# Moving the next group's projections beside the expert search, with the weight buffer cut in half pieces

## The chip, the cores and the metric

The kernel runs on one core of a Trainium2 chip. The metric is the device time of one execution in microseconds (us). The core has a matrix engine (PE; its weight loads are listed as PEld), a vector engine (DVE), a scalar engine (ACT), GpSimd (POOL), a sync engine (SP) that here only starts transfers, and 16 DMA engines. Each engine runs its own instruction list in order; engines meet only through semaphores.

## The reference

One encoder layer over 1024 tokens of width 1024, all in float32.

```
h = rmsnorm(x)
q_sb,k_sb,v_sb, q_ca,k_ca,v_ca, gate_sb, gate_ca = split(h @ w_in)
o_sb = stick_breaking_attention(q_sb, k_sb, v_sb)      # 8 heads x 64, causal
o_ca = chunked_rel_attention(q_ca, k_ca, v_ca, bias)   # 8 heads, own chunk + 8 before
m = sigmoid(gate_sb) * (o_sb @ w_sb_proj) + sigmoid(gate_ca) * (o_ca @ w_ca_proj)
x = x + m @ w_out
h2 = rmsnorm(x)
scores = (h2 @ w_query) . sub_keys        # 8 heads x 2 halves x 128 keys
16 best of each half -> 256 sums -> 16 best experts per head, g = softmax
x = x + sum over the 128 experts of a token: g * gelu(u_e . h2) * v_e
y = rmsnorm(x)
```

Each token picks 8 x 16 = 128 experts of 16384; every expert has a row of 4 KB in `peer_u` and one in `peer_v`. So 2 x 1024 x 128 rows of 4 KB are gathered, 1074 MB.

## The kernel before

Tokens are 8 blocks of 128. Two programs are interleaved on every engine.

**Retrieval** is a loop over slots: slot k handles, for the 128 tokens of a block, one of their 128 experts (1024 slots in all). POOL issues one gather of 128 rows of `peer_u` (L599), DVE multiplies them with h2 and sums (L1333), and 48 slots later (`LAG`) POOL gathers the rows of `peer_v` for the slot (L609) and PE adds the weighted rows, four slots at a time (L888). There are 8 row buffers for u and 8 for v. POOL issues a u gather and a v gather in turn, in order: a v gather that waits for PE to free its buffers (`v_free`) also holds the u gathers behind it. Every 32 slots SP stores the expert weights and loads them back turned (L520, L524) and waits for the store in between.

**The front** computes everything up to the chosen experts, in four groups of two blocks. A group is a list of ticks in six stages: P (normalise x, transpose, project q, k, v: six pieces of `w_in`), SB (stick-breaking attention), CA (chunk attention), GM (gates, the two branch projections and their sum: four pieces of `w_in`, four half-size ones of `w_sb_proj` and `w_ca_proj`), X (two pieces of `w_out`, residual, norm), Q (four pieces of `w_query`, key scores, and the search on DVE in 20 steps per 128 tokens and quarter of the heads). A weight piece is 1024 x 512 floats, 2 MB. The weights do not stay in SBUF, so each group loads all of them again.

`tick_plan` lays the ticks on the slots: 235 ticks of group 0 run before slot 0, the rest of group 0 at two ticks a slot, and groups 1 to 3 at one pace in which a tick of P, SB, GM and X weighs 2 and one of CA and Q weighs 1. `merge` then makes each engine's list from it:

```python
def merge(front, retrieve):
    before, counts = tick_plan()
    for _ in range(before):
        next(front)
    for k in range(NSLOT + LAG + 16):
        retrieve(k)
        for _ in range(counts[k]):
            next(front)
```

By that plan the stages stand beside these slots (ticks in brackets):

| stage | group 1 | group 2 | group 3 |
|---|---|---|---|
| P | 70 to 116 (56) | 303 to 350 (56) | 551 to 598 (56) |
| SB | 116 to 149 (39) | 350 to 396 (55) | 598 to 657 (71) |
| CA | 149 to 171 (52) | 396 to 418 (52) | 657 to 679 (52) |
| GM | 171 to 215 (52) | 418 to 462 (52) | 679 to 723 (52) |
| X | 215 to 232 (21) | 462 to 479 (21) | 723 to 740 (21) |
| Q | 232 to 303 (170) | 479 to 551 (170) | 740 to 812 (170) |

Q of group 0 has slots 0 to 70; slots 812 to 1023 have no front beside them.

The weight buffer `w_ring` has two places of one piece. SP loads piece k as soon as piece k-2 has been used up (`load_piece`, L376), so a piece is asked for one piece ahead. In CA a step (one head of one block, 16 per group) has three ticks: PE computes the scores (L740) and transposes the probabilities of the step before (L749) at tick 0; DVE adds the bias (L1171) and ACT takes the exponential (L967) and then the transposed probabilities of the step before (L981) at tick 1; DVE inverts the sum (L1176), ACT scales (L973) and PE multiplies the step before with v (L764) at tick 2.

## Time and profile before

| | |
|---|---|
| median of 3 runs | 3731.13 us (3713.32 to 3739.5) |
| profiled execution | 3747.7 us, span of its records 3746.0 us |
| PE, DVE, POOL, ACT busy | 67%, 54%, 60%, 15% of the span |
| moved | 1294.16 MB, mean 345 GB/s |
| gathered rows / other transfers | 1077.31 MB (74.6% of the 16 engines' span) / 214.99 MB (16.1%) |

The profile has the busy time of each engine, the rate of the DMA engines in any stretch, the waits of each engine with what ended them, and the time from the issue of a transfer to its landing. A stretch in which the DMA engines move as much as anywhere is one in which they set the pace; one in which they move less is paced by something else.

### The profile page before, as it was taken

The page shows a single profiled execution, that of the slowest core. Times are in us where ns is not written, and L with a number is a line of the kernel's source. Part 1 is how long each engine was busy: PE and PEld are TensorE (multiplying, and loading weights), DVE is VectorE, ACT ScalarE, POOL GpSimd, SP SyncE. Part 2 cuts the span into 40 slices and gives each one's busy share as a digit, 9 for nine tenths or more (in the row PEclk, how much of TensorE's full clock was granted, in tenths as well). Part 3 has the DMA queues.
Part 4 walks back from the last instruction along what each step waited for, and adds up shares of the span by engine and source line. Part 5 has one row for each costly group of instructions (what it writes and reads, how often), then busy time and mean ns, then how long its engine had stood idle before and what let it go on. Part 6 is the DMA issues. An engine that isn't in the chain of part 4 may idle for free.

```text
span 3746.0 us, 29138 instructions
## 1 busy us (share of the span) xinstructions
PE 2493.0 (67%) x9744; PEld 1119.8 (30%) x9744; DVE 2010.4 (54%) x4900; ACT 568.6 (15%) x1179; POOL 2237.7 (60%) x2076
## 2 busy tenths in 40 slices
PE   7888447688676567988776567997876653333334
PEld 5543214343222234444222134444322220000000
DVE  0102994464348963754448973674334995445440
ACT  1221010133011010433101110343201100000000
POOL 1000477675567775764666775685466767777774
PEclk9689778887888788987887778897787875566655
DMA  6224799998999999996999999998799999999997
GB/s 220 75 85 168 254 361 394 389 395 305 382 384 399 403 387 390 388 347 244 373 397 395 402 379 406 371 354 320 275 364 405 403 329 379 408 408 409 407 405 259
DMA packets 447734, 1294.16 MB, mean 345 GB/s; under 512 B 81040, under 2 KB 95384, under 8 KB 447456
## 3 DMA queue, kind: packets, MB, share of 16 engines
q0 software_dynamic: 295712, 1077.31, 74.6%
q1 hardware_dynamic: 151872, 214.99, 16.1%
q8 instruction: 77, 1.26, 0.1%
q14 instruction: 73, 0.60, 0.0%
HBM read 1274.03 MB, written 21.26 MB: 346 GB/s over the span
## 4 chain that ended last, share of the span: by engine, by line
PE 30%; DMA 25%; POOL 24%; issue 11%; DVE 8%; ACT 2%; SPq 0%; POOLq 0%; ACTq 0%; DVEq 0%
POOL v_rows L609 13%; POOL u_rows L599 11%; DMA v_rows<-in_peer_v,index_turned 10%; PE front L655 10%; DMA w_ring<-in_w_in 7%; PE sums L888 7%; DVE u_rows L1333 3%; DMA v_dram<-v_stage 2%; PE front L764 2%; PE front L696 2%; DMA wts_dram<-expert_wts 2%; PE front L724 2%; PE front L707 2%; PE front L644 2%; PE front L740 2%
## 5 line engine op out<-in xcount | busy, mean ns | idle before, releaser
L1333 DVE CUSTOM_DVE_ANT_0 u_rows<-u_rows,h 128x1024 f32<-128x1024 f32 x1024 | 1244.2, 1220 | 830.9 <-DMA u_rows<-in_peer_u,index_all 830.7
L609 POOL DMA_INDIRECT v_rows<-in_peer_v,index_turned x1024 | 1130.8, 1104 | 753.7 <-PE sums L888 474.4
L599 POOL DMA_INDIRECT u_rows<-in_peer_u,index_all x1024 | 1097.2, 1072 | 713.6 <-DVE index_all L1273 341.2
L888 PE MATMUL sums<-v_rows,expert_wts_spread 128*32 128x512 f32 x4096 | 721.0, 839 | 796.3 <-DMA v_rows<-in_peer_v,index_turned 796.0
L655 PE MATMUL front<-w_ring,hT 128*128 128x512 f32 x1280 | 622.4, 640 | 135.3 <-DMA w_ring<-in_w_in 135.3
L888 PEld LDWEIGHTS sums<-v_rows,expert_wts_spread 128*32 128x32 f32 x4096 | 133.1, 136 | 1261.4 <-DMA v_rows<-in_peer_v,index_turned 845.2
L655 PEld LDWEIGHTS front<-w_ring,hT 128*128 128x128 f32 x1280 | 255.8, 207 | 510.0 <-issue 364.3
L644 PE MATMUL front<-hT,w_ring 128*128 128x256 f32 x1024 | 235.1, 390 | 12.4 <-DMA w_ring<-in_w_in 9.5
L644 PEld LDWEIGHTS front<-hT,w_ring 128*128 128x128 f32 x1024 | 197.9, 195 | 64.3 <-issue 26.4
L907 ACT ACT_TABLE_LOAD x75 | 96.2, 1283 | 434.2 <-DVE dots L1333 170.0
L1171 DVE CUSTOM_DVE_ANT_0 ca_prob<-front,ca_bias 128x640 f32<-128x640 f32 (+4 forms) x64 | 42.1, 658 | 187.2 <-PE front L740 119.4
L764 PE MATMUL front<-ca_probT,ca_v 128*64 128x128 f32 x480 | 95.8, 362 | 68.0 <-ACT ca_probT L981 68.0
L1139 DVE TENSOR_SCALAR sb_soft<-front 128x256 f32<-128x256 f32 (+1 forms) x160 | 62.5, 390 | 142.2 <-PE front L699 121.6
L655 PE MATMUL front<-w_ring,mT 128*128 128x512 f32 x256 | 119.1, 622 | 7.3 <-issue 6.6
L696 PE MATMUL front<-head_queriesT,sb_k 64*128 64x256 f32 (+1 forms) x320 | 113.1, 436 | 9.6 <-DMA sb_k<-kT_dram 6.9
L670 PE MATMUL front<-w_ring,oT 128*128 128x512 f32 x256 | 114.3, 595 | 0.0
L1184 DVE TENSOR_TENSOR gates<-gates,front 128x512 f32<-128x512 f32 x32 | 22.0, 686 | 166.5 <-PE front L670 166.5
L707 PE MATMUL front<-sb_soft,neg_suffix 128*128 128x256 f32 (+1 forms) x320 | 107.5, 420 | 2.2 <-DVE sb_soft L1145 2.2
L764 PEld LDWEIGHTS front<-ca_probT,ca_v 128*64 128x64 f32 x480 | 73.7, 183 | 98.3 <-ACT ca_probT L981 85.7
L724 PE MATMUL front<-sb_wts,sb_v 128*64 128x256 f32 (+1 forms) x320 | 100.8, 407 | 3.0 <-ACT oT L960 3.0
L793 PE MATMUL front<-ident,query 128*128 128x128 f32 x128 | 25.1, 328 | 110.4 <-ACT query L1017 110.4
L740 PE MATMUL front<-ca_k,head_queriesT 64*128 64x512 f32 (+3 forms) x192 | 92.5, 624 | 0.6 <-DMA ca_v<-v_dram 0.6
(121 smaller groups left out, 2083.2 us busy)
## 6 DMA issues: line engine op xcount, KB each, us to landing
w_ring<-in_w_in SPq DMA_DIRECT2D x40, 2048.0 KB, 19.0
w_ring<-in_peer_w_query SPq DMA_DIRECT2D x16, 2048.0 KB, 19.3
w_ring<-in_w_out SPq DMA_DIRECT2D x8, 2048.0 KB, 19.0
u_rows<-in_peer_u,index_all POOLq DMA_INDIRECT x1024, 8.5
v_rows<-in_peer_v,index_turned POOLq DMA_INDIRECT x1024
ca_bias<-bias_dram SPq DMA_DIRECT2D x32, 320.0 KB, 6.2
w_ring<-in_w_sb_proj SPq DMA_DIRECT2D x8, 1024.0 KB, 11.9
w_ring<-in_w_ca_proj SPq DMA_DIRECT2D x8, 1024.0 KB, 17.4
```

What stands on the lines that cost most here:

```text
L599: pool.indirect_dma_start(u_rows[:, n % RU, :], None, expert_u[0], bass.IndirectOffsetOnAxis(idx[:, chunk, n % GE:n % GE + 1], 0)).then_in ...
L609: pool.indirect_dma_start(v_rows[:, n % RV, :], None, expert_v[0], bass.IndirectOffsetOnAxis(idx4[:, chunk, j, at:at + 1], 0)).then_inc(v_ ...
L644: mm = nc.tensor.matmul(front[:, bank, tile * T:(tile + 1) * T], ring[:, slot, c, cols], hT[:, c, :], start=(c == 0), stop=(c == NC - 1))
L655: mm = nc.tensor.matmul(front[:, bank, :], lhsT[:, c, u * P:(u + 1) * P], ring[:, slot, c, :], start=(c == 0), stop=(c == NC - 1))
L670: mm = nc.tensor.matmul(front[:, bank, :], oT[:, PAIRS * s + c, u * P:(u + 1) * P], ring[:, slot, c, :], start=(c == 0), stop=(c == PAIRS ...
L696: mm = nc.tensor.matmul(z[:, c0:T], sb_k[pair % 2][head, j * P:(j + 1) * P], qkT[head, pair, c0:T], start=True, stop=True)
L707: mm = nc.tensor.matmul(z[:, c0:T], neg_suffix[:, :], soft[:, n % SB_ZSLOTS, c0:], start=False, stop=True, skip_group_check=True)
L724: mm = nc.tensor.matmul(front[head, 5, c0:T], sb_v[pair % 2][:, j, head], sbw[:, n % SB_WSLOTS, c0:], start=(j == GB * gi + 1), stop=(j == ...
L740: mm = nc.tensor.matmul(front[:, 2 * (n % 2) + part, 0:b - a], queries, ca_k[pair % 2][head, first * P + a:first * P + b], start=True, sto ...
L764: mm = nc.tensor.matmul(front[head, 4 + pair % 2, qb * P:(qb + 1) * P], ca_v[pair % 2][:, first + k, head], probT[:, k, :], start=(k == 0) ...
L888: mm = nc.tensor.matmul(sums[j * GE:(j + 1) * GE, a, :], wx[:, chunk % 2, at, j, :], v_rows[:, m % RV, a * HALF:(a + 1) * HALF], start=fir ...
L1333: nc.vector.tensor_tensor_reduce(row, row, h2[:, b % (2 * GB), :], 1.0, 0.0, ALU.mult, ALU.add, dots[:, c % 2, n % GE:n % GE + 1]).then_in ...
```

## The change

- **Order.** P of group g+1 no longer stands ahead of SB of that group but beside Q of group g: its 56 ticks are dealt out evenly over the 170 ticks of Q (`in_order`). Both write different parts of the scratch arena: the search buffers move up to KB 16 to 26, which `queryT`, `scores`, `cand` and `hot` now partly share, and the transposed h2 gets the place of x1 (`h2T`), so it is written after x1 has been stored.
- **Weights.** `w_ring` has four places of half a piece (1 MB); a branch piece fills one. In GM all four go round; beside Q two serve P and two serve `w_query`; in X two serve `w_out`. A half is loaded when the use before it in its place is over (`LOADS`).
- **Ticks.** P, GM and X steps become smaller (2 row groups a tick, half by half). The CA step is spread: transposing at tick 1, exponential and taking at tick 2, scaling at tick 0 of the next step, the product with v at tick 1 two steps on. CA has 55 ticks, X 22.
- **Pace.** `tick_plan` weighs ticks by stage: 0.9 for SB, GM and X, 0.65 for CA, 0.66 for Q with P. 239 ticks run before slot 0.

```diff
+def in_order(project, attend, search):
+    yield from project(0)
+    for gi in range(NG):
+        yield from attend(gi)
+        beside = project(gi + 1) if gi + 1 < NG else None
+        passed, ticks = 0, q_ticks(gi)
+        for t, _ in enumerate(search(gi)):
+            while beside and passed < p_ticks(gi + 1) * (t + 1) // ticks:
+                next(beside)
+                passed += 1
+            yield
...
+def ring_plan():
+    uses = [[] for _ in range(SLOTS)]
+    for gi in range(NG):
+        for i in range(GATE):
+            for e in range(2):
+                uses[(2 * i + e) % SLOTS if gi == 0 else e].append((gi, i, e))
+        n = 0
+        for i in range(GATE, WO):
+            for e in range(1 if is_branch(i) else 2):
+                uses[n % SLOTS].append((gi, i, e))
+                n += 1
+        for i in range(WO, PIECES):
+            for e in range(2):
+                uses[e].append((gi, i, e))
+        for g in range(QG):
+            for e in range(2):
+                uses[2 + e].append((gi, PIECES + g, e))
+    return {use: (slot, n, of[n - 1] if n else None) for slot, of in enumerate(uses) for n, use in enumerate(of)}
...
+def released_at(gi, i, e):
+    if i >= PIECES:
+        return gi, "search", Q_EVERY * (blocks(gi) * (i - PIECES + 1) - 1) + 4
...
+def stage_costs(gi):
+    wide = blocks(gi) == GB
+    unit = 0.9 if wide else 0.5
+    return [unit] * sb_ticks(gi) + [0.65] * ca_ticks(gi) + [unit] * (merge_ticks(gi) + x_ticks(gi))
...
-        ring = sb("w_ring", [P, 2, NC, HALF])
+        ring = sb("w_ring", [P, SLOTS, HC, HALF])
...
-                for t in range(CA_TICKS):
+                for t in range(ca_ticks(gi)):
                     n = t // CA_EVERY
-                    if t % CA_EVERY == 0 and n < CA_STEPS:
+                    if t % CA_EVERY == 0 and n < ca_steps(gi):
                         ca_scores(gi, n)
-                    if t % CA_EVERY == 0 and 0 <= n - 1 < CA_STEPS:
+                    if t % CA_EVERY == 1 and 0 <= n - 1 < ca_steps(gi):
                         ca_turn(gi, n - 1)
-                    if t % CA_EVERY == 2 and 0 <= n - 1 < CA_STEPS:
-                        ca_values(gi, n - 1)
+                    if t % CA_EVERY == 1 and 0 <= n - 2 < ca_steps(gi):
+                        ca_values(gi, n - 2)
```

By the new plan the stages stand beside these slots:

| stage | group 1 | group 2 | group 3 |
|---|---|---|---|
| SB | 89 to 122 | 330 to 377 | 584 to 646 |
| CA | 122 to 157 | 377 to 412 | 646 to 680 |
| GM | 157 to 202 | 412 to 457 | 680 to 726 |
| X | 202 to 221 | 457 to 476 | 726 to 744 |
| Q, with P of the next group | 221 to 330 | 476 to 584 | 744 to 852 (no P) |

Q of group 0 with P of group 1 has slots 0 to 89; slots 852 to 1023 have no front beside them.

Three places show the move. PE in CA of group 2, before (scores, transposes of the step before, row products of retrieval, product with v of the step before):

```order
L740 MATMUL front<-ca_k_64,head_queriesT 128x512
L740 MATMUL front<-ca_k_64,head_queriesT 128x128
L749 MATMUL front<-ident,ca_prob 128x128 x5
L888 MATMUL sums<-v_rows,expert_wts_spread 32x512 x8
L764 MATMUL front<-ca_probT,ca_v_66 64x128 x5
L740 MATMUL front<-ca_k_64,head_queriesT 128x512
L740 MATMUL front<-ca_k_64,head_queriesT 128x128
L749 MATMUL front<-ident,ca_prob 128x128 x5
L764 MATMUL front<-ca_probT,ca_v_66 64x128 x5
```

and in the changed kernel (L931 scores, L940 transposes, L955 product with v, L1081 row products):

```order
L940 MATMUL front<-ident,ca_prob 128x128 x5
L955 MATMUL front<-ca_probT,ca_v_67 64x128 x5
L1081 MATMUL sums<-v_rows,expert_wts_spread 32x512 x8
L931 MATMUL front<-ca_k_65,head_queriesT 128x512
L931 MATMUL front<-ca_k_65,head_queriesT 128x128
L940 MATMUL front<-ident,ca_prob 128x128 x5
L955 MATMUL front<-ca_probT,ca_v_67 64x128 x5
```

The order of kinds is alike, but the product with v is now that of two steps before, and the row products stand between a step's last product and the next scores.

SP in Q of group 2, in the changed kernel (L527 loads a half piece, L665 and L667 are the store of the chosen indices and its turned load, L675 and L679 those of the expert weights, L586 stores k):

```order
L527 DMA w_ring<-in_peer_w_query 128x4x512 x2
L665 DMA idx_dram<-index_all 128x32
L667 DMA index_turned<-idx_dram 128x4x8
L527 DMA w_ring<-in_w_in 128x4x512 x2
L665 DMA idx_dram<-index_all 128x32
L667 DMA index_turned<-idx_dram 128x4x8
L527 DMA w_ring<-in_w_in 128x4x512
L675 DMA wts_dram<-expert_wts 128x32
L679 DMA expert_wts_turned<-wts_dram 128x4x8
L586 DMA kT_dram<-k_stage 128x2x256
L527 DMA w_ring<-in_peer_w_query 128x4x512 x2
```

The weight halves of both stages and the stores of k and v share SP's list with the two round trips, for which SP waits. Before, only `w_query` pieces stood there, one per two searches.

SP at the end of GM and in X of group 2, in the changed kernel (L642 loads x for the residual, L540 the next group's x, L651 stores x1):

```order
L527 DMA w_ring<-in_w_out 128x4x512 x2
L675 DMA wts_dram<-expert_wts 128x32
L679 DMA expert_wts_turned<-wts_dram 128x4x8
L527 DMA w_ring<-in_peer_w_query 128x4x512 x2
L642 DMA x_52<-in_x 128x1024 x2
L540 DMA xb<-in_x 128x1024 x2
L527 DMA w_ring<-in_w_out 128x4x512 x2
L527 DMA w_ring<-in_w_in 128x4x512
L651 DMA x_dram<-x_52 128x1024
```

The two halves of the second `w_out` piece now stand behind four loads of x.

## Rows read from the trace of the kernel before

**Rows 1.** Busy time, granted clock, DMA share and rate by stretch of the run.
```profile
core 0: us, PE busy (x) PEld busy (x) DVE busy (x) ACT busy (x) POOL busy (x), PEclk, DMA share, GB/s
0.00:379.00 379.00, 317.11 (x936) 180.58 (x937) 56.95 (x192) 69.82 (x170) 13.24 (x32) 0.85 0.40 137
379.00:563.00 184.00, 77.89 (x242) 35.51 (x240) 181.02 (x574) 21.23 (x38) 107.56 (x96) 0.71 0.88 311
563.00:816.00 253.00, 202.78 (x932) 110.50 (x932) 130.05 (x266) 48.40 (x118) 175.13 (x156) 0.90 1.01 391
816.00:905.00 89.00, 63.61 (x264) 30.34 (x264) 37.93 (x93) 32.08 (x69) 52.19 (x50) 0.70 0.90 340
905.00:1062.00 157.00, 119.14 (x398) 47.02 (x396) 65.34 (x108) 16.36 (x24) 91.36 (x86) 0.87 0.94 357
1062.00:1343.00 281.00, 173.54 (x664) 63.32 (x668) 225.93 (x683) 34.48 (x57) 200.47 (x178) 0.80 1.03 401
1343.00:1645.00 302.00, 253.22 (x1120) 134.07 (x1112) 167.37 (x348) 70.27 (x172) 208.93 (x181) 0.89 0.99 378
1645.00:1759.00 114.00, 83.48 (x372) 49.31 (x369) 41.04 (x95) 36.72 (x67) 50.03 (x51) 0.70 0.74 270
1759.00:1910.00 151.00, 116.40 (x403) 45.51 (x400) 65.70 (x107) 17.35 (x25) 94.69 (x88) 0.90 0.99 371
1910.00:2193.00 283.00, 169.62 (x664) 62.86 (x668) 226.52 (x686) 34.73 (x57) 200.31 (x179) 0.79 1.03 400
2193.00:2540.00 347.00, 297.54 (x1304) 154.88 (x1296) 201.30 (x422) 88.11 (x220) 240.00 (x209) 0.90 0.98 373
2540.00:2652.00 112.00, 83.95 (x354) 50.22 (x355) 40.64 (x94) 39.12 (x69) 50.52 (x51) 0.67 0.77 286
2652.00:2813.00 161.00, 121.83 (x408) 49.29 (x406) 65.39 (x107) 16.34 (x23) 92.54 (x85) 0.85 0.91 344
2813.00:3102.00 289.00, 176.84 (x672) 66.99 (x672) 227.49 (x688) 31.28 (x51) 198.73 (x181) 0.77 1.00 378
3102.00:3650.00 548.00, 189.28 (x832) 31.54 (x832) 272.55 (x442) 9.40 (x16) 419.90 (x419) 0.59 1.02 404
3650.00:3746.00 96.00, 46.82 (x208) 7.82 (x208) 5.14 (x7) 2.95 (x5) 42.11 (x45) 0.57 0.75 263
```

**Rows 2.** Waits from 379 to 563: engine, line, waited for, total us, times, longest.
```profile
POOL u_rows L599 <- DVE dots L1333: 59.1, 39, 2.3
```

**Rows 3.** Waits from 2540 to 2652 (CA of group 3).
```profile
ACT ca_prob L967 <- DVE ca_neg_top L1171: 65.7, 15, 7.3
POOL v_rows L609 <- PE sums L888: 46.2, 5, 16.3
```

**Rows 4.** Page, groups by line: retrieval's products on PE.
```profile
L888 PE MATMUL sums<-v_rows,expert_wts_spread 128*32 128x512 f32 x4096 | 721.0, 839 | 796.3 <-DMA v_rows<-in_peer_v,index_turned 796.0
```

**Rows 5.** Waits from 905 to 1062 (GM of group 1).
```profile
POOL v_rows L609 <- PE sums L888: 41.2, 5, 12.6
PE front L655 <- DMA w_ring<-in_w_in: 29.6, 3, 10.4
```

**Rows 6.** DMA issues: destination, source, queue, count, KB each, median us to landing.
```profile
w_ring<-in_w_in SPq DMA_DIRECT2D x40, 2048.0 KB, 19.0
w_ring<-in_peer_w_query SPq DMA_DIRECT2D x16, 2048.0 KB, 19.3
w_ring<-in_w_sb_proj SPq DMA_DIRECT2D x8, 1024.0 KB, 11.9
w_ring<-in_w_ca_proj SPq DMA_DIRECT2D x8, 1024.0 KB, 17.4
x<-in_x SPq DMA_DIRECT2D x8, 512.0 KB, 24.2
```

**Rows 7.** The same for all loads of the weight buffer together.
```profile
DMA to landing us min/median/max: 4.9/18.8/28.7
```

**Rows 8.** Waits on SP's list, whole run.
```profile
SPq L512 <- DMA idx_dram<-index_all: 290.2, 32, 21.2
SPq L524 <- DMA wts_dram<-expert_wts: 259.7, 32, 22.4
```

More of the change, by code:

```diff
@@ new lines, in sb_adds_before, with ca_steps, ca_before, piece_ticks @@
+def sb_adds_before(gi, n):
+    groups = sum(sb_steps(g) - 2 * PAIRS for g in range(gi))
+    return groups + sum(sb_step(gi, k)[2] > 0 for k in range(n))
+def ca_steps(gi):
+    return PAIRS * blocks(gi) * 2
+def ca_before(gi):
+    return PAIRS * 2 * first_block(gi)
+def piece_ticks(gi, i):
+    return 2 * units_of(gi, i) if is_branch(i) else 4 * units_of(gi, i)
+def piece_at(gi, i):
+    first = 0 if i < GATE else GATE if i < WO else WO
+    return (P_UNITS_AT if i < GATE else 0) + sum(piece_ticks(gi, n) for n in range(first, i))
@@ new lines, with loads_at @@
+RING = ring_plan()
+def released_at(gi, i, e):
+    if i >= PIECES:
+        return gi, "search", Q_EVERY * (blocks(gi) * (i - PIECES + 1) - 1) + 4
+    stage = "project" if i < GATE else "merge" if i < WO else "add"
+    if e == 0 and not is_branch(i):
+        return gi, stage, piece_at(gi, i) + 2 * units_of(gi, i)
+    return gi, stage, unit_done(gi, i, units_of(gi, i) - 1)
+def loads_at():
+    found = {}
+    for use in sorted(RING):
+        before = RING[use][2]
+        if before is not None:
+            found.setdefault(released_at(*before), []).append(use)
+    return found
@@ L439, in sp_front @@
[L439 to L450 removed]
+                b0, nb = GROUPS[gi]
@@ L544, in _ @@
             sp.dma_start(gf[:, :], norm_final.rearrange("(a d) -> a d", a=1).to_broadcast([P, D])).then_inc(gf_in, 16)
-            def all_groups():
-                for gi in GROUPS:
-                    yield from sp_front(gi)
-            merge(all_groups(), slot)
+            merge(in_order(project, attend, search), slot)
             sp.wait_ge(y_stored, 16 * NB)
@@ L660, in branch_half @@
-            def branch_half(gi, i, u, half):
-                slot, bank = (PIECES * gi + i) % 2, u
-                s = (i - 6) % 4 // 2
-                if half == 0:
+                for c in range(HC):
+                    mm = nc.tensor.matmul(front[:, bank, tile * width:(tile + 1) * width], ring[:, slot, c, cols], hT[:, HC * e + c, 0:width],
+                                          start=(e == 0 and tile == 0 and c == 0), stop=(e == 1 and c == HC - 1), skip_group_check=True)
+                if tile == 1:
+                    if e == 1:
+                        mm.then_inc(unit_full, 1)
+                    elif u == 1:
+                        mm.then_inc(half_used, 1)
@@ new lines, in rows_tick @@
+            def rows_tick(gi, i, t, lhsT):
+                units = blocks(gi)
+                e, u, part = t // (2 * units), t // 2 % units, t % 2
+                bank = unit_index(gi, i, u) % 2
+                slot = RING[gi, i, e][0]
+                if e == 0 and part == 0:
+                    begin_unit(gi, i, u)
+                if u == 0 and part == 0:
+                    half_in(gi, i, e)
+                for c in (2 * part, 2 * part + 1):
+                    mm = nc.tensor.matmul(front[:, bank, :], lhsT[:, HC * e + c, u * P:(u + 1) * P], ring[:, slot, c, :],
+                                          start=(e == 0 and c == 0), stop=(e == 1 and c == HC - 1))
+                if part == 1:
+                    if e == 1:
+                        mm.then_inc(unit_full, 1)
+                    elif u == units - 1:
+                        mm.then_inc(half_used, 1)
@@ L890, in slot @@
                 mm.then_inc(v_free, 1)
-            def all_groups():
-                for gi in GROUPS:
-                    yield from pe_front(gi)
             pe.wait_ge(filled, 7)
-            merge(all_groups(), slot)
+            merge(in_order(project, attend, search), slot)
         @block.scalar
```

886 lines of the change are left out of this document (469 added, 417 removed).

## The prediction, made before the changed kernel was run

> **What bounds the kernel now.** I read first the rates by stretch [rows 1]. The cuts are the stages of the plan, at the slots' own times: 379 is slot 0, 563 the start of P of group 1; CA of groups 1 to 3 is 816 to 905, 1645 to 1759 and 2540 to 2652, GM the stretch after each, 3102 the end of the front. With no front beside it retrieval moves 404 GB/s over 548 us, and X with Q reaches 400 and 401. That is the ceiling that this kernel shows. Where a stretch is at it, the DMA engines set the pace, and neither PE (0.35 to 0.86 busy) nor DVE matters. So I keep the account in time lost against 404 GB/s: length x (1 - rate/404).
>
> | stretch | lost us |
> |---|---|
> | 0 to 379, no retrieval yet | 250 |
> | 379 to 563, first search | 42 |
> | CA of groups 1, 2, 3 | 14 + 38 + 33 = 85 |
> | GM of groups 1, 2, 3 | 18 + 12 + 24 = 54 |
> | P with SB (253, 302, 347 us) | 8 + 19 + 27 = 54 |
> | X with Q (281, 283, 289 us) | 2 + 3 + 19 = 24 |
> | last 96 us | 34 |
>
> These make 543 us, and 3746 - 543 = 3203 us is 1294 MB at 404 GB/s. The change moves the same rows and the same weights, so it can gain only by lowering this list.
>
> **First search.** DVE is busy 181 of 184 us and POOL waits 59 us for its dots [rows 1, 2]: two ticks of search a slot are more than DVE can do. The new plan has 139 ticks on 89 slots, 1.56 a slot, and the weights of P now travel here too. DVE work falls from 2.6 us a slot (181/70) to about 1.3 for the dot and (181 - 70 x 1.3)/139 x 1.56 = 1.0 for the search, some 2.4 us with P's norms, against 89 slots of 1.05 MB plus some 19 MB of weights and stores = 112 MB, 278 us or 3.1 us a slot. It becomes a transfer-bound stretch. Lost: 42 now, between 0 (at the ceiling) and 42; I take 12, nearer the rate that X with Q holds.
>
> **CA.** 16 steps take 112 us in group 3, 7.0 a step, at 286 GB/s. ACT waits 66 us for DVE's biased scores, and POOL 46 us for PE to free v buffers [rows 1, 3]: a step's chain is longer than the 22 slots need. Two things change. First, 34 or 35 slots now stand here. If a step stayed at 7.0 us, the stretch would be 112 us plus 12 slots of 0.70 us on PE (721/1024) [rows 4] = 120 us and would move 32 + 12.6 = 44.6 MB, worth 110 us: 10 lost instead of 33. The same for group 2 gives 122 us for 43.4 MB (107 us), 15 lost; group 1 comes to its ceiling. So even the old chain leaves about 25 of 85. Second, the scaling and the product with v are taken one tick or one step later, which can only shorten it. Ends 0 and 85; I take 25, as the switches between stages stay.
>
> **GM.** PE stands still 30 us in three waits for weights, and POOL 41 us for PE [rows 1, 5]. A 2 MB gate piece lands in 19 us, but only a branch piece's worth of PE work covers it. With four half places a half is asked for three halves ahead, 12 ticks = 10 slots = 34 us, against 12 to 17 us for 1 MB [rows 6]. The supply is enough too: 12 MB in 149 us (45 slots of rows, 12.6 MB of weights and 1 to 2 MB of x are 60 MB). Lost between 0 and 54; I take 25, since PE is busy 0.75 of the stage in any case.
>
> **X gets a cost.** The halves of the second `w_out` piece are asked for when those of the first are used up, 4 ticks = 3.5 slots = 12 us ahead, and now stand behind four 512 KB loads of x, which land in 24 us [rows 6]. Before, the whole piece was asked for 8 ticks ahead. PE may stop twice per group by up to 12 us. While it stops, rows already asked for still land, so I lose 7 us per group, 20 in all; ends 0 and 3 x 24 = 72.
>
> **Q with P.** A `w_query` piece is now asked for at tick 24 of 40, 16 ticks = 10 slots = 31 us ahead, before one whole piece (56 ticks). It lands in 19 us, at worst 29 [rows 6, 7]. Ahead of it SP can be held by the round trips of indices and weights, mean 9 and 8 us, at worst 21 and 22 [rows 8]. 19 + 9 = 28 is in time; the worst pairs are late. P's halves have 12 ticks, 24 us, for 12 to 17. Q's 24 lost become 30. P's own share moves here, SB stays a chain of PE (0.86 busy over P and SB of group 3): the 54 stay. The last 34 stay.
>
> **Before slot 0.** 239 ticks for 235: at 379/235 = 1.6 us a tick, 6 us more, with the first 10 ticks of P beside the search; the looser CA steps may give that back. I take 0, ends -10 and +15.
>
> **Sum.** 250 + 12 + 25 + 25 + 20 + 54 + 30 + 34 = 450 for 543: 93 us less. The profiled execution took 3747.7, 1.7 more than its span; 3747.7 - 93 = 3655. The median of the runs is 16.6 below it, so the forecast for the median is 3638 us, 2.5% faster.
>
> Two rules of the Trainium skill speak against this, both from "DMA: Bandwidth & Descriptors". Its Specifications name about 358 GB/s as the HBM limit of one core. The trace does not agree: 404 GB/s over 548 us. By that limit the middle of the run, at 370, would be at its bound already and only the first search could gain, some 30 us. Its "Anatomy of one DMA" gives each transfer a fixed cost of about 2 us beside its bytes, so an estimate from it charges 64 further weight transfers up to 128 us if none overlap.
>
> **Rivals.**
>
> *No change, 3716 us.* Halving a load does not halve its landing: 1 MB takes 11.9 to 17.4 us, 2 MB 19.0 [rows 6]. If halves land one after the other, not side by side, GM's twelve need 12 x 14.6 = 175 us where the stage wants 149: 26 us more in each of three stages, 78 in all, 3638 + 78. For it: one hardware queue serves them all. Against: in GM now 2 MB arrive per 19 us, and P's weights came beside the rows at 391 GB/s in 563 to 816 [rows 1]. A middle that cannot move more than its present 370 GB/s would end in the same band, at 3731 - 30 = 3701; the 404 of the tail speaks against it, and it has 0.02 of this outcome's chance. The page's two figures would both be seen here.
>
> *Better, 3568 us.* CA, GM and X lose nothing: 25 + 25 + 20 = 70 us less. For it: X and Q show that full rate beside PE and DVE work is possible. Against: SB, GM and CA all have chains of their own.
>
> *Slower, 3775 us.* One mechanism in Q: the `w_query` halves come late. With SP held 21 us and a landing of 29 us [rows 7, 8] a pair takes 50 us for 31 available, 19 late, at 12 changes 228 us of PE standing. In GM of group 1 30 us of such waits went with 18 lost [rows 1, 5], so 0.6 of it is lost: 137 us, 3638 + 137. PE's list is in order, so the row products and through them POOL stand behind the wait. It cancels the gain of 93 from 93/(12 x 0.6) = 13 us late on average. Against: these are the worst values of 32 or 72 loads, and a starved row stream should leave its rate to the weights.
>
> **How the numbers follow.** Forecast 0.54, no change 0.18, better 0.15, slower 0.13. One per cent (37 us) is about what this kernel's runs can tell from no change: their spread is 26 us. Faster than 3694: nearly all of the first, all of the better, a little of the second: 0.71. Within 1%, 3694 to 3768: most of the second and the edge of the others, 0.16. Slower 0.13. The range is 3565 to 3750: it takes in the better case and the no-change case, and leaves out most of the slower one and a corner below.
>
> **What would show it.** Right: slot 0 still near 379; the search of group 0 at 390 GB/s or more with DVE no longer full; CA above 370 GB/s at 110 to 120 us; no weight wait of PE over 5 us in GM; the front ends at slot 852 near 3115 and the tail's slots still take 2.6 us. Wrong: PE waiting for `w_ring` in X by over 12 us at a time (X mis-sized), or in Q at every 40th tick (the slower rival); waits of PE in GM with halves landing after 25 us (no change); CA steps still at 7 us with lost time (CA mis-sized); a first slot after 395 us (the start).

## The result: 4.6% faster, and more than the range allowed

The changed kernel takes 3553.9 us (median of 4 runs, 3544.7 to 3570.9) beside 3728.6 us before (4 runs): a ratio of 0.9539, 95% interval 0.9486 to 0.9593, so it is faster. The forecast was 3638 us with a range of 3565 to 3750, so the sign was right and the size was not: 175 us came where 93 were forecast, and the time lies 11 us below the range.

The profile after, cut at its own stages (slot 0 at 377, SB of group 1 from 615, then CA, GM, X and the search with P beside it), answers to [rows 1]:

```profile
core 0: us, PE busy (x) PEld busy (x) DVE busy (x) ACT busy (x) POOL busy (x), PEclk, DMA share, GB/s
0.00:377.00 377.00, 323.95 (x993) 188.63 (x994) 61.06 (x199) 72.93 (x176) 16.90 (x36) 0.86 0.43 143
377.00:615.00 238.00, 166.00 (x604) 90.19 (x602) 203.87 (x613) 24.35 (x43) 149.49 (x131) 0.84 1.01 377
615.00:721.00 106.00, 89.18 (x399) 44.30 (x398) 68.32 (x164) 38.54 (x103) 77.01 (x65) 0.89 0.95 354
721.00:822.00 101.00, 68.51 (x336) 28.90 (x337) 54.45 (x121) 33.59 (x70) 77.89 (x72) 0.80 1.03 407
822.00:968.00 146.00, 119.30 (x396) 45.16 (x394) 67.49 (x109) 17.05 (x24) 98.42 (x93) 0.91 1.03 404
968.00:1040.00 72.00, 48.33 (x160) 17.64 (x161) 28.69 (x47) 5.20 (x8) 40.90 (x38) 0.79 1.03 406
1040.00:1392.00 352.00, 245.51 (x998) 116.59 (x996) 253.85 (x731) 42.85 (x69) 245.37 (x219) 0.85 1.02 395
...
2206.00:2390.00 184.00, 172.17 (x784) 82.49 (x776) 138.30 (x321) 77.14 (x202) 144.19 (x120) 0.97 1.00 381
2390.00:2491.00 101.00, 78.04 (x414) 43.81 (x415) 55.24 (x118) 40.51 (x69) 73.64 (x69) 0.80 1.03 405
2491.00:2647.00 156.00, 126.26 (x425) 47.59 (x422) 69.02 (x110) 16.35 (x23) 103.81 (x98) 0.92 1.03 399
2647.00:2703.00 56.00, 39.30 (x128) 14.49 (x128) 27.06 (x44) 5.68 (x9) 35.70 (x33) 0.82 1.03 407
2703.00:3016.00 313.00, 161.83 (x668) 53.69 (x672) 249.07 (x723) 31.90 (x49) 237.14 (x215) 0.72 1.01 387
3016.00:3473.00 457.00, 154.70 (x688) 25.85 (x680) 219.75 (x357) 6.44 (x11) 352.34 (x343) 0.60 1.01 396
3473.00:3569.00 96.00, 36.47 (x208) 6.73 (x208) 5.36 (x7) 2.95 (x5) 42.16 (x45) 0.73 0.75 268
```

CA, GM and X stand at 399 to 407 GB/s, the ceiling of 404 itself, where CA had been at 270 to 340 and GM at 344 to 371 [rows 1]. CA takes 101 to 104 us for 34 or 35 slots, where 22 slots took 89 to 114. The bytes are the same, by the page's line on transfers:

```profile
DMA packets 448759, 1294.17 MB, mean 363 GB/s; under 512 B 82064, under 2 KB 96408, under 8 KB 448480
```

and the page's list of issues (columns as in [rows 6]) has the weights in halves:

```profile
w_ring<-in_w_in SPq DMA_DIRECT2D x80, 1024.0 KB, 12.9
w_ring<-in_peer_w_query SPq DMA_DIRECT2D x32, 1024.0 KB, 18.8
w_ring<-in_w_out SPq DMA_DIRECT2D x16, 1024.0 KB, 12.1
```

PE no longer waits for weights in GM at all; in X its longest wait for them is 2.8 us in group 1, 4.2 in group 2 and 3.3 in group 3, once each:

```profile
PE front L817 <- DMA w_ring<-in_w_out: 2.8, 1, 2.8
PE front L817 <- DMA w_ring<-in_w_out: 4.2, 1, 4.2
```

So the account of the prediction, us lost against 404 GB/s, can be drawn up again (length x (1 - rate/404) over every stretch; "search" is Q of groups 1 to 3, after with P beside it):

| | before | forecast | after |
|---|---|---|---|
| before slot 0 | 250 | 250 | 244 |
| first search | 42 | 12 | 16 |
| CA | 85 | 25 | 0 |
| GM | 54 | 25 | 2 |
| X | 0 | 20 | -1 |
| P and SB | 54 | 54 | 36 |
| search | 23 | 30 | 29 |
| tail and last 96 us | 35 | 34 | 41 |
| sum | 543 | 450 | 366 |

(The forecast counted X's zero in its line for X with Q.) As the bytes are the same, the 177 us by which the span fell are the difference of the two sums: CA 85, GM 52, first search 26, P and SB 18, and the small entries together -4. A second profile of the changed kernel (after_again, below) sums to 352 us, with 26 for P and SB instead of 36, so a difference of some 10 us in one entry, or 15 in a sum, can be that of the execution.

### The profile page after: what moved, and what is told of

Its sections match the earlier page's. It is cut to its first block, busy times and chain, and to the rows that moved or that the text cites. A ratio compares the mean times of both kernels' runs of the same rounds, so it can differ in the third digit from the quotient of the medians.

```text
span 3569.2 us, 29209 instructions
## 1 busy us (share of the span) xinstructions
PE 2447.8 (69%) x9744; PEld 1091.2 (31%) x9744; DVE 2009.3 (56%) x4900; ACT 577.0 (16%) x1182; POOL 2262.9 (63%) x2076
## 4 chain that ended last, share of the span: by engine, by line
POOL 34%; DMA 28%; PE 22%; issue 12%; DVE 3%; ACT 1%; SPq 0%; POOLq 0%; ACTq 0%; DVEq 0%
POOL v_rows L762 18%; DMA v_rows<-in_peer_v,index_turned 17%; POOL u_rows L752 16%; PE sums L1081 7%; PE front L817 4%; DMA idx_dram<-index_all 3%; DMA w_ring<-in_w_in 3%; PE front L798 2%; DMA u_rows<-in_peer_u,index_all 2%; PE front L885 1%; PE front L915 1%; PE front L858 1%; PE front L897 1%; PE front L931 1%; DVE u_rows L1540 1%
## 5 line engine op out<-in xcount | busy, mean ns | idle before, releaser
L752 POOL DMA_INDIRECT u_rows<-in_peer_u,index_all x1024 | 1109.3, 1083 | 682.8 <-DVE index_all L1474 333.9
L762 POOL DMA_INDIRECT v_rows<-in_peer_v,index_turned x1024 | 1143.9, 1117 | 581.0 <-PE sums L1081 296.7
L1081 PE MATMUL sums<-v_rows,expert_wts_spread 128*32 128x512 f32 x4096 | 724.6, 843 | 902.3 <-DMA v_rows<-in_peer_v,index_turned 896.5
L1081 PEld LDWEIGHTS sums<-v_rows,expert_wts_spread 128*32 128x32 f32 x4096 | 133.0, 135 | 1354.2 <-DMA v_rows<-in_peer_v,index_turned 962.7
L817 PE MATMUL front<-w_ring,hT 128*128 128x512 f32 x768 | 359.7, 617 | 21.3 <-DMA w_ring<-in_w_in 21.3
L798 PE MATMUL front<-hT,w_ring 128*128 128x256 f32 x1024 | 249.9, 398 | 11.7 <-DMA w_ring<-in_w_in 10.3
L858 PE MATMUL front<-w_ring,h2T 128*128 128x512 f32 x512 | 246.2, 625 | 0.0
L817 PEld LDWEIGHTS front<-w_ring,hT 128*128 128x128 f32 x768 | 146.8, 198 | 231.4 <-issue 204.9
L858 PEld LDWEIGHTS front<-w_ring,h2T 128*128 128x128 f32 x512 | 101.4, 204 | 143.6 <-issue 141.9
L931 PE MATMUL front<-ca_k,head_queriesT 64*128 64x512 f32 (+3 forms) x192 | 82.5, 546 | 39.6 <-ACT ca_probT L1173 35.2
L1147 ACT ACTIVATE sb_wts<-front 128x256 f32<-128x256 f32 (+1 forms) x160 | 57.6, 361 | 193.1 <-PE front L901 162.6
L1344 DVE TENSOR_TENSOR sb_soft<-front,sb_soft 128x256 f32<-128x256 f32 (+1 forms) x160 | 63.1, 395 | 43.6 <-ACT sb_soft L1137 43.3
## 6 DMA issues: line engine op xcount, KB each, us to landing
w_ring<-in_w_out SPq DMA_DIRECT2D x16, 1024.0 KB, 12.1
```

Source lines behind the costliest of these rows:

```text
L752: pool.indirect_dma_start(u_rows[:, n % RU, :], None, expert_u[0], bass.IndirectOffsetOnAxis(idx[:, chunk, n % GE:n % GE + 1], 0)).then_in ...
L762: pool.indirect_dma_start(v_rows[:, n % RV, :], None, expert_v[0], bass.IndirectOffsetOnAxis(idx4[:, chunk, j, at:at + 1], 0)).then_inc(v_ ...
L798: mm = nc.tensor.matmul(front[:, bank, tile * width:(tile + 1) * width], ring[:, slot, c, cols], hT[:, HC * e + c, 0:width], start=(e == 0 ...
L817: mm = nc.tensor.matmul(front[:, bank, :], lhsT[:, HC * e + c, u * P:(u + 1) * P], ring[:, slot, c, :], start=(e == 0 and c == 0), stop=(e ...
L858: mm = nc.tensor.matmul(front[:, 4, :], h2T[:, i, c, :], ring[:, slot, c % HC, :], start=(c == 0), stop=(c == NC - 1))
L931: mm = nc.tensor.matmul(front[:, 2 * (n % 2) + part, 0:b - a], queries, ca_k[pair % 2][head, first * P + a:first * P + b], start=True, sto ...
```

## The experiments

Each kernel is timed against the kernel before, in interleaved rounds on one chip. The kernel before read 3729 to 3752 us at the median beside them, so ratios are compared rather than times. The account of each kernel's own profile is at the end of this section.

**CA: slots or chain?** The change does two things to CA at once. Five kernels take them apart. b_pace gives the kernel before 35 slots in CA and takes them from the other stages (a second line of its edit, not shown, ends the front 4 slots earlier):

```diff
-    return [(P_TICKS, 2), (sb_ticks(gi), 2), (CA_TICKS, 1), (GM_TICKS, 2), (X_TICKS, 2), (Q_TICKS, 1)]
+    return [(P_TICKS, 19), (sb_ticks(gi), 19), (CA_TICKS, 16), (GM_TICKS, 19), (X_TICKS, 19), (Q_TICKS, 9)]
```

> The kernel before, with the pace of its stages alone changed: chunk attention (CA) stands beside 35 slots instead of 22, the other stages beside 2 to 5 fewer each; order, weight buffer and ticks are as before. Theory A (CA lost time because 22 slots are too few for its chain of 7 us a step): CA takes about 120 us at over 360 GB/s, the 85 us lost in the three CA stretches fall to about 25, the total falls by about 50 to 3680 us. Theory B (the step's chain itself is what costs, and only its new order removes it): the CA stretch grows with its slots to 140 us, the total stays within 15 us of 3730.

Measured: 3681.8 us, ratio 0.9859 (0.9804 to 0.9915). b_ca_order gives the kernel before the new order of the step and keeps 23 slots:

```diff
-                    if t % CA_EVERY == 0 and 0 <= n - 1 < CA_STEPS:
+                    if t % CA_EVERY == 1 and 0 <= n - 1 < CA_STEPS:
                         ca_turn(gi, n - 1)
-                    if t % CA_EVERY == 2 and 0 <= n - 1 < CA_STEPS:
-                        ca_values(gi, n - 1)
+                    if t % CA_EVERY == 1 and 0 <= n - 2 < CA_STEPS:
+                        ca_values(gi, n - 2)
...
-                    if t % CA_EVERY == 1 and n < CA_STEPS:
+                    if t % CA_EVERY == 2 and n < CA_STEPS:
                         ca_exp(gi, n)
-                    if t % CA_EVERY == 2 and n < CA_STEPS:
-                        ca_scale(gi, n)
+                    if t % CA_EVERY == 0 and 0 <= n - 1 < CA_STEPS:
+                        ca_scale(gi, n - 1)
...
```

> The kernel before, with the new order of the CA step alone (transposes at tick 1, exponential and taking at tick 2, scaling at tick 0 of the next step, product with v two steps on); CA keeps 23 slots. Theory B: a step falls from 7.0 us to about 5.5, CA from 112 to 90 us, the total by about 50 to 3680 us. Theory A: a step gains less than 0.5 us, the total stays within 20 us of 3730.

Measured: 3654.2 us, ratio 0.9774 (0.9706 to 0.9842). b_both has the two together:

> The kernel before with both parts of CA: the new order of the step and 35 slots. The order alone left 31 us lost in CA, the slots alone 9, both together should leave 0: CA at 400 GB/s and more. As the other stages give up slots, Q and P lose some of it. If the two parts only overlap, the total is near that of the order alone, 3645 to 3655; if they added up it would be 3737 - 56 - 83 = 3598.

Measured: 3671.6 us, ratio 0.9795 (0.9769 to 0.9821), above the 3645 to 3655 expected. The other way round, a_old_ca puts the old order into the changed kernel (the diff above, reversed), and a_ca22 takes the slots away (`[0.65] * ca_ticks(gi)` becomes `[0.41] * ca_ticks(gi)`):

> The changed kernel with the old order of the CA step, all else (35 slots for CA, merged projections, half pieces) as changed. Theory A: the stretch holds its ceiling, a step is hidden under its 2.1 slots, total within 15 us of 3554. Theory B: steps go back to 7 us and more, CA takes 120 us instead of 101 to 105, three times 17 us: about 3605.

> The changed kernel with the new order of the CA step, but CA beside 23 or 24 slots; the 11 freed slots go to the other stages. Theory A: CA moves under 330 GB/s again and loses 15 to 30 us in each group, and the slots taken up elsewhere are moved at the ceiling: about 3554 + 60 = 3615. Theory B: the new order keeps a step under 5 us, which 23 slots cover but for some 5 us a group: about 3570.

Measured: a_old_ca 3599.4 us, 0.9656 (0.9598 to 0.9715); a_ca22 3589.1 us, 0.96 (0.9544 to 0.9657). In the kernel before either part alone removes most of CA's lost 85 us: 9 are left with the slots, 31 with the order, 1 with both. The two parts overlap there. In the changed kernel CA needs both: with the old order it loses 27 us, with 23 or 24 slots 26. By the ratios the old order costs 1.2% of the whole (about 44 us, near the 3605 of theory B) and the missing slots 0.6% (about 23 us, with intervals that overlap). CA of group 3, in b_pace, b_ca_order, b_both, a_old_ca and a_ca22 in turn:

```profile
2492.00:2599.00 107.00, 81.32 (x430) 44.44 (x433) 57.73 (x122) 40.39 (x71) 73.00 (x70) 0.82 1.00 385
```
```profile
2499.00:2586.00 87.00, 66.92 (x364) 39.67 (x360) 40.92 (x94) 40.37 (x69) 52.85 (x50) 0.84 0.91 354
```
```profile
2486.00:2590.00 104.00, 82.22 (x450) 44.95 (x450) 56.86 (x120) 42.52 (x72) 78.01 (x73) 0.84 1.02 403
```
```profile
2389.00:2503.00 114.00, 84.83 (x414) 47.34 (x415) 54.99 (x117) 39.26 (x69) 65.23 (x67) 0.76 0.94 356
```
```profile
2433.00:2518.00 85.00, 65.13 (x358) 39.33 (x359) 41.60 (x96) 38.98 (x68) 50.70 (x48) 0.84 0.92 352
```

Two things are to be seen beside [rows 1]. The old 112 us for 22 slots become 87 us for 23 by the order alone. And the granted clock of PE in the stretch, 0.67 before, is 0.82 or more in the first three, so PE's busy time for the same work falls: 354 products took 84 us before, 364 take 67 us in b_ca_order. The products of single steps in the kernel before (CA of group 2), and in b_ca_order (CA of group 3; start, us, line, count; in brackets the wait before them):

```profile
1689.19 1.31 PE L764 MATMUL front<-ca_probT,ca_v 128*64 128x128 f32 x10 [1.86 <-ACT ca_probT L981]
1690.42 1.34 PE L740 MATMUL front<-ca_k,head_queriesT 64*128 64x512 f32 x4
1691.70 0.77 PE L749 MATMUL front<-ident,ca_prob 128*128 128x128 f32 x5
1694.23 2.21 PE L764 MATMUL front<-ca_probT,ca_v 128*64 128x128 f32 x10 [1.77 <-ACT ca_probT L981]
1696.38 2.50 PE L740 MATMUL front<-ca_k,head_queriesT 64*128 64x512 f32 x4
1698.80 1.33 PE L749 MATMUL front<-ident,ca_prob 128*128 128x128 f32 x5
1701.34 2.40 PE L764 MATMUL front<-ca_probT,ca_v 128*64 128x128 f32 x10 [1.21 <-ACT ca_probT L981]
```
```profile
2532.52 1.34 PE L740 MATMUL front<-ca_k,head_queriesT 64*128 64x512 f32 x4 [0.85 <-ACT ca_probT L981]
2533.80 0.77 PE L749 MATMUL front<-ident,ca_prob 128*128 128x128 f32 x5
2534.49 1.31 PE L764 MATMUL front<-ca_probT,ca_v 128*64 128x128 f32 x10
2536.65 1.34 PE L740 MATMUL front<-ca_k,head_queriesT 64*128 64x512 f32 x4 [0.85 <-ACT ca_probT L981]
```

The kernel before has steps of both speeds, side by side: scores, transposes and products with v of 1.34, 0.77 and 1.31 us in one step, of 2.50, 1.33 and 2.40 in the next. The factor is nearly two, as between the clock's two levels, 1.2 and 2.4 GHz, and the granted clock of that slow step (1696 to 1701) is 0.50. Of the 14 groups of scores that its trace shows in CA of group 3, eight took 2.50 us; in b_ca_order it is two of 15. The waits change less. In the steps shown of the kernel before PE waits 1.2 to 1.9 us for ACT before the products with v, in CA of group 3 18 us in all; in b_ca_order it waits 0.85 us before a step's scores, 10 us in all, until ACT has copied the transposed probabilities of two steps before. A step without row products is 4.1 us from scores to scores there and 5.1 with them (2536.65 to 2541.71), for a mean of 7.0 before. CA of group 1 is the exception: its clock stayed at 0.72 (0.70 before), and it lost 14.5 us with the new order as it had lost 14.1 without. The new order gained where the clock came back, in groups 2 and 3; how much of the gain is the shorter wait and how much the clock, no run separates.

b_both also shows that it matters where the slots come from. Its CA loses nothing, and yet it is no faster than the order alone: the slots for CA came out of Q and P, which lost 20 and 13 us more. In the old sequence a slot given to CA is taken from another stage.

**GM: which property of the ring?** a_coarse keeps the half transfers but asks for a gate piece's halves only when the gate piece before is wholly used, in fixed places:

```diff
-                uses[n % SLOTS].append((gi, i, e))
-                n += 1
+                uses[2 if is_branch(i) else e].append((gi, i, e))
...
-    if e == 0 and not is_branch(i):
+    if e == 0 and not is_branch(i) and stage != "merge":
...
```

> The changed kernel with the weight buffer in GM used as before: the gate pieces always take places 0 and 1, the branch pieces place 2, and both halves of a gate piece are asked for only when the gate piece before is wholly used up, so 4 ticks ahead. Theory C (the half pieces in a ring are what took away GM's lost time): PE stops about 7 to 10 us at each of three gate pieces again, GM falls from 404 to about 370 GB/s, 12 to 15 us lost in each of three groups, total near 3554 + 42 = 3596. Theory D (GM gained from its pace, and the waits for weights cost nothing while rows are under way): GM stays within 3 us per group, total within 12 us of 3554.

Measured: 3570.6 us, ratio 0.9538 (0.9459 to 0.9617), the changed kernel's own, though the interval is wide; by the profile GM loses 2 us, as there. PE does stop for gate weights again, 32 us in the three groups, and nothing is lost by it. So the three halves of notice, on which the prediction's GM step rested, are worth nothing here. a_wait_both adds one wait to a_coarse:

```diff
+                    if GATE <= i < WO and e == 0:
+                        half_in(gi, i, 1)
```

> The kernel a_coarse with one wait more: in GM, PE starts a gate piece only when both of its halves have landed, as with a whole piece. a_coarse held 402 to 403 GB/s in GM with gate pieces asked for only 4 ticks ahead. Theory G (what took GM's lost time away is that PE can start on the half that lands first): 7 us stops come back, GM loses 10 us or more a group, total about 35 us over a_coarse, near 3605. Theory H (GM's lost time went with the steadier pace, and short stops cost nothing): GM stays within 3 us a group, total as a_coarse, 3570.

Measured: 3589.7 us, ratio 0.9579 (0.9536 to 0.9622). By the ratios it is 0.4% slower than a_coarse (some 15 us of the 35 expected), inside the intervals; by the profiles GM is plain, and the sums differ by 18 us. GM of group 2 in a_coarse, then in a_wait_both with its waits:

```profile
1635.00:1784.00 149.00, 117.76 (x401) 44.45 (x394) 66.93 (x108) 16.66 (x23) 98.98 (x92) 0.91 1.03 402
```
```profile
1638.00:1798.00 160.00, 121.10 (x404) 46.23 (x396) 66.31 (x108) 16.66 (x23) 95.77 (x93) 0.85 0.97 373
```
```profile
POOL v_rows L760 <- PE sums L1081: 37.7, 5, 17.1
PE front L817 <- DMA w_ring<-in_w_in: 37.6, 3, 17.7
```

The waits of the kernel before are back (three a stage, 24 to 38 us a group, 94 us in all, for 89 before), and GM loses 31 us where a_coarse loses 2. What pays is that PE can begin on the half that lands first and works on it while the other lands. In GM theory G holds; of the 52 us won there this carries 29. The other 23 are not the weight waits, as those are as long as before; what they are is not settled by a run of its own. GM already lost 11 to 14 us less in the kernels with a changed CA, b_pace, b_ca_order and b_both.

**X and the price of a stop.** a_x_one puts all halves of `w_out` in one place, so that PE must stop three times in each group:

```diff
-                uses[e].append((gi, i, e))
+                uses[0].append((gi, i, e))
```

> The changed kernel with all four halves of w_out in one place of the ring, so that each is asked for when the half before it has been used up: PE must stop for a landing (12 us) three times in each group, 9 times beside retrieval, 108 us, less what it waits for rows anyway. The prediction's exchange rate (0.6 us lost for each us that PE stands for weights, and 12 us ahead means a stop) gives about 3554 + 60 = 3614. The rival (rows already asked for and the spare rate of a drained row stream cover it, so the lost time is small until a stop exceeds the 8 us of the v buffers) gives under 15 us: about 3565.

Measured: 3663.1 us, ratio 0.98 (0.9736 to 0.9864), 98 us over the changed kernel by the ratios. X of group 2 and its wait:

```profile
1822.00:1913.00 91.00, 48.18 (x144) 18.52 (x142) 28.24 (x46) 5.20 (x8) 39.06 (x36) 0.74 0.81 310
```
```profile
PE front L817 <- DMA w_ring<-in_w_out: 36.4, 3, 17.5
```

PE stood 38 + 36 + 35 = 109 us for weights in X, and X lost 75 us: 0.68 for each us, near the 0.6 of the prediction (which GM of the kernel before gives too, 54 lost for 89). The rival's 15 us fail for these stops, 8.5 to 17.5 us each; its 8 us of buffers stand in no row. But the price is not one number. In a_wait_both PE stood 94 us in GM, in stops of 2.6 to 17.7 us, most of them as long as here, and GM lost 31: 0.33 for each us. In a_coarse PE stood 32 us in GM, in stops of up to 10.6 us but mostly under 6, and GM lost 2. One difference that the traces show is the distance: the stops of a_x_one begin some 22 us apart, those of a_wait_both some 40. No run tests whether that is the cause.

**The merge itself.** a_serial puts P back behind the search of the group before, with the ring, CA and ticks as changed and the plan weighted anew for it:

```diff
...
-        beside = project(gi + 1) if gi + 1 < NG else None
-        passed, ticks = 0, q_ticks(gi)
-        for t, _ in enumerate(search(gi)):
-            while beside and passed < p_ticks(gi + 1) * (t + 1) // ticks:
-                next(beside)
-                passed += 1
-            yield
+        yield from search(gi)
+        if gi + 1 < NG:
+            yield from project(gi + 1)
```

> The changed kernel with the projections back in their own stage behind the search of the group before (56 ticks at weight 0.74, the search at 0.42), ring, CA and small ticks as changed. Theory E (the merge matters through the slots it frees: a slower search in group 0): the first search has 2.4 ticks a slot and DVE is full again, 20 to 30 us lost there, P loses 15 us as before, the others stay: near 3554 + 35 = 3590. Theory F (the merge by itself carries a large part of the gain): near 3650.

Measured: 3640.3 us, ratio 0.9727 (0.9675 to 0.9779), between the two theories and nearer to F. That was not a clean undoing: P, dense again, had only the two places it has beside Q. a_serial4 gives it all four (`uses[(2 * i + e) % SLOTS]` for every group):

> The kernel a_serial with all four places of the ring for the projections, so that a half is asked for a piece ahead. a_serial lost 86 us: P lost 47 us in three stretches and the first search 56. If P's loss there came from its two places, P falls back to about 15 us and the total to about 3608; the rest of the loss (first search beside 56 slots, SB and P with too few slots) is the price of not merging. If P's loss is that of the dense projections themselves, the total stays at 3640.

Measured: 3613.1 us, ratio 0.9625 (0.959 to 0.9659). P lost 47 us in a_serial and 16 in a_serial4, as expected. The first search, 56 slots for 139 ticks, in a_serial4:

```profile
370.00:539.00 169.00, 81.56 (x198) 38.80 (x196) 165.76 (x545) 18.43 (x35) 82.48 (x75) 0.65 0.80 268
```

DVE is busy 166 of 169 us and the stretch loses 57 us, where the changed kernel loses 16. The merge alone is therefore 42 us of span (408 lost against 366): the first search gains 41 and P 16, SB 15, the later searches pay 14, and the start, the tail and the other entries, which differ as much between executions of one kernel, take 16 back. By the ratios it is 0.9%, some 32 us; against the second profile of the changed kernel, with its sum of 352 us, it would be 56.

**Fewer blocks in the first group.** The largest entry left is 244 us before slot 0. g11222 has five groups, `GROUPS = [(0, 1), (1, 1), (2, 2), (4, 2), (6, 2)]`:

> The changed kernel with five groups of 1, 1, 2, 2, 2 blocks. A first group of one block halves the work before slot 0 (377 us with 244 us lost in it) but loads all weights once more, 38 MB, now beside retrieval: 94 us at 404 GB/s. If the work before slot 0 scales with the blocks, slot 0 comes near 215 us, 160 us earlier, and the total is near 3554 - 160 + 94 = 3490. If it is bound by what does not scale (weights at 110 us and more, DVE steps, latencies of small steps), slot 0 comes near 270 us and the total stays near 3540; group 1 must be done by slot 128, and if retrieval waits for it, the total is above 3570.

Measured: 3631.8 us, ratio 0.9713 (0.9653 to 0.9774), slower than the changed kernel. The start scales as hoped, and what follows does not: to slot 0, and then SB and the search of group 1:

```profile
0.00:232.00 232.00, 172.50 (x704) 106.84 (x704) 37.09 (x127) 40.85 (x104) 15.94 (x35) 0.85 0.68 229
...
320.00:370.00 50.00, 39.63 (x124) 25.86 (x124) 21.12 (x63) 16.34 (x53) 8.44 (x9) 0.59 0.54 174
...
535.00:730.00 195.00, 142.96 (x613) 85.69 (x611) 118.89 (x353) 21.61 (x37) 96.90 (x88) 0.86 0.92 343
```

Slot 0 comes 145 us earlier, but the list loses 322 us, only 44 less, where group 1 has its whole front beside 91 slots; and the further set of weights and loads, 41 MB, is 103 us of transfer at 404 GB/s.

**More slots for SB.** a_sb_more gives SB 38, 54 and 69 slots (`[1.02] * sb_ticks(gi) + [0.60] * ca_ticks(gi) + [0.87] * ...`):

> The changed kernel with SB beside more slots (38, 54, 69 instead of 33, 47, 62) and CA beside 32, GM beside 43. In SB PE is busy 172 of 184 us in group 3, so it sets the pace; 7 more slots of 1.05 MB there take no more time than PE needs anyway. If that holds, the 36 us lost in SB fall to about 12 and the total falls by up to 20 us, to 3535; if the stage grows with its slots, or CA falls below its ceiling with 32 slots, it stays at 3554.

Measured: 3559.2 us, ratio 0.9484 (0.9462 to 0.9506), on another chip than the changed kernel, so both were run once more side by side:

> The changed kernel once more, to have it on the same chip and beside the same runs of the kernel before as the next one. Ratio 0.954 within 0.003 if chips do not matter to the ratio; near 0.948 if the gap between this kernel and the one with more slots for SB was the chip's.

> The changed kernel with SB beside 38, 54 and 69 slots, beside the changed kernel itself. If more slots for SB recover lost time (28 us lost there against 36), it is 5 to 10 us faster than the changed kernel; if SB grows with its slots, the two are within 3 us of each other.

Measured: the changed kernel 3559.6 us, 0.9537 (0.9512 to 0.9561); this one 3547.9 us, 0.9491 (0.9467 to 0.9516). SB of group 3 in the two:

```profile
2204.00:2389.00 185.00, 171.81 (x784) 82.49 (x776) 137.72 (x321) 77.60 (x202) 146.37 (x122) 0.97 1.00 380
```
```profile
2195.00:2394.00 199.00, 175.62 (x796) 82.82 (x796) 148.15 (x336) 77.93 (x202) 154.42 (x137) 0.95 1.02 393
```

PE's work for the stage stays at 172 to 176 us, seven more slots stand beside it, and the rate goes to 393. SB loses 7 us in its three stretches where the changed kernel beside it loses 26. It is the fastest kernel of the study, 12 us below the change at the median: its slowest run took 3550.2 us, the changed kernel's fastest beside it 3557.6, though the intervals of the two ratios touch. In the first of its two profiles SB still lost 28 us, so the gain in SB is not the same in every execution.

The account of all profiles, us lost against 404 GB/s, with the ratio:

| | start | first search | CA | GM | X | P | SB | search | sum | ratio |
|---|---|---|---|---|---|---|---|---|---|---|
| before | 250 | 42 | 85 | 54 | 0 | 16 | 39 | 23 | 543 | 1 |
| b_pace | 249 | 42 | 9 | 42 | 0 | 29 | 31 | 43 | 478 | 0.9859 |
| b_ca_order | 248 | 43 | 31 | 43 | 0 | 16 | 35 | 21 | 469 | 0.9774 |
| b_both | 248 | 42 | 1 | 40 | 0 | 29 | 32 | 43 | 467 | 0.9795 |
| a_serial | 243 | 57 | -2 | 0 | -1 | 47 | 50 | 22 | 446 | 0.9727 |
| a_serial4 | 239 | 57 | -2 | 0 | -1 | 16 | 51 | 15 | 408 | 0.9625 |
| a_ca22 | 248 | 14 | 26 | 11 | -1 | | 32 | 30 | 396 | 0.96 |
| a_old_ca | 237 | 15 | 27 | 7 | -1 | | 29 | 27 | 372 | 0.9656 |
| a_wait_both | 237 | 19 | 4 | 31 | 1 | | 34 | 20 | 379 | 0.9579 |
| a_coarse | 245 | 18 | 1 | 2 | -1 | | 35 | 29 | 361 | 0.9538 |
| a_x_one | 256 | 15 | 3 | 1 | 75 | | 38 | 33 | 453 | 0.98 |
| changed | 244 | 16 | 0 | 2 | -1 | | 36 | 29 | 366 | 0.9539 |
| after_again | 244 | 19 | 3 | 4 | -1 | | 26 | 27 | 352 | 0.9537 |
| sb_more_again | 248 | 16 | 5 | 1 | -1 | | 7 | 31 | 337 | 0.9491 |

(The sums hold the tail and the last 96 us too, 29 to 41 us in every kernel.) A profile is one execution, and the starts alone read 237 to 249 us in kernels that do not differ there; a_old_ca's was its fastest run, which is why its row looks better than its ratio.

## Why the prediction was right in sign and short in size

The step that failed is the sizing of what the change leaves in CA, GM and X: 25 + 25 + 20 = 70 us were kept as lost, and 1 us in all was found. P and SB kept 54 and lost 36.

- **The bound** was read rightly. The transfers were the pace, 404 GB/s the ceiling, and the time came out of the lost list and out of nothing else: 1294 MB before and after. The 358 GB/s of the Trainium skill's "DMA: Bandwidth & Descriptors" (Specifications) would have allowed only the first search's part. The trace disagrees once more, with 395 to 407 GB/s in every stretch but SB, the first and the last search and the two ends.
- **First search**: 12 forecast, 16 found, but partly by luck. The working had 112 MB and 278 us of transfers against 2.4 us of DVE a slot, 214 us. The stretch moved 90 MB in 238 us at 377 GB/s, short of the 390 named as a sign, with DVE busy 204 us and POOL still waiting 47 us for its dots. The working counted both gathers for all 89 slots; the v gathers begin only at slot 48 (`LAG`), which takes 25 MB off. So transfers at the ceiling, 222 us, and DVE are much closer together than it said.
- **CA is the term that was mis-sized most: 25 forecast, 0 found.** That "even the old chain leaves about 25 of 85" came out as 27 in a_old_ca, with 14 each in groups 2 and 3. Then the new order was said to only shorten the chain and was given nothing. It is worth those 27 us in the changed kernel and 54 in the kernel before. The step had two gaps. PE's own waits for ACT, 18 us in CA of group 3, were given no value, though they fall to 10 in b_ca_order. And the granted clock of 0.67 beside CA [rows 1] was taken as a constant, so that the 7.0 us a step counted most of PE's products at half speed. The reason given for the 25, switches between stages, had no row.
- **GM: 25 forecast, 2 found, and for another reason.** The prediction gave the credit to earlier notice. a_coarse took the notice away and lost nothing; a_wait_both took away the start on half a piece as well and lost 29 us more. "PE is busy 0.75 of the stage in any case" was no reason for a loss: PE is busy 0.80 to 0.82 of it now, at 399 to 404 GB/s.
- **X: 20 forecast, -1 found.** The price of a stop, 0.6, was near the 0.68 of a_x_one, though not near the 0.33 of a_wait_both. The stop itself was not there: the halves of `w_out` landed in 12.1 us at the median, just in the 12 us that there are, and PE waited 2.8 to 4.2 us. The four loads of x ahead of them had been given their landing of the crowded case of [rows 6], 24 us; they took 15 and 18.
- **P and SB: 54 forecast, 36 found.** P's own 16 us were said to move along with P. Spread over the searches, which held 395 GB/s with them in groups 1 and 2, little of them is left: the searches lose 29 us with P beside them for 23 without.
- **Search with P**: 30 forecast, 29 found. The slower rival did not come: PE never waited for `w_query` in the searches of groups 1 to 3, and the longest wait for any weights there was 6.2 us. In the first search it was 11.4 us, for a half of P.
- **Before slot 0**: 0 forecast, 6 less found; a difference that the same kernels show among themselves.
- **The rivals.** No change by halves landing one after the other: 1 MB took 12 to 13 us at the median and GM's twelve were in time. The estimate from the fixed cost of a transfer in the Trainium skill's "DMA: Bandwidth & Descriptors" (Anatomy of one DMA), up to 128 us for 64 more transfers, is not borne out: the halves cost nothing that the list shows. That section gives the cost for transfers issued from GpSimd, and the weight loads here are issued from SP. The better case, "CA, GM and X lose nothing", is the one that came; its 3568 missed P's 16 us.
- **The range** failed through the terms, not through the rivals: three ends "between 0 and x" were read rightly, the value was then taken a third or a half up from 0 in all three, in one direction, and the low end was set 3 us under the better case. The signs it named fell the same way: CA was above 370 GB/s, but in 101 to 104 us and not 110 to 120, and the front ended at 3016, not near 3115.

## What to carry to other kernels

Where one resource has a ceiling that some stretches reach, write the gap to it as a list in us and ask of each entry what holds it. In CA, GM and X here the entry went to zero and not to half of it, so a remainder wants a row that names what holds it next; in SB, where PE was busy 172 of 184 us, there was one. A latency-bound stage gained from more of the background work beside it and from a looser order, and needed both here. Read the matrix engine's granted clock in such a stage: part of its products in the trace may be at half speed, and be at full speed after the change. For streamed weights, starting on the half that has landed was worth more than asking for it earlier. A stop of the in-order engine cost between 0.3 and 0.7 of its length when it lasted 8 to 18 us, and nearly nothing when it lasted a few us; take a range and not one price.

## What the runs showed of the hardware

- The granted clock in CA of group 3 was 0.67 in the kernel before, 0.82 with 35 slots, 0.84 with the new order. The products of a step took 2.50, 1.33 and 2.40 us in some steps and 1.34, 0.77 and 1.31 in others, within one stage of one run.
- A 1 MB weight load from `w_in` or `w_out` landed in 12 to 13 us at the median beside the row stream, one of `w_query` in 19, and a 2 MB load before the change in 19. From issue to landing that is 81 to 87 GB/s for the smaller pieces of `w_in` and `w_out` and 110 for the larger, in stages where all transfers together moved up to 404 GB/s.
- CA, GM and X of the changed kernel held 399 to 407 GB/s with PE busy 0.64 to 0.82 of the stretch; the tail without any front moved 396 to 408 in the different runs.
- Stops of PE for weights cost 0.68 us of lost transfer time for each us in a_x_one (109 us stopped, 75 lost), 0.33 in a_wait_both (94 stopped, 31 lost) and 0.06 in a_coarse (32 stopped, 2 lost).
